# Redistributing the mixing pieces of later token tiles over the expert stages of a hybrid layer

### Which function is being tuned?

```python
q = jnp.einsum('bsd,de->bse', h, w_query)...          # 8 heads x 2 halves
scores = jnp.einsum('bshpd,hpnd->bshpn', q, sub_keys)
s_top, i_top = lax.top_k(scores, 16)                  # then top 16 of the 256 sums
expert = i1 * N_KEYS + i2                             # 128 experts per token
gates = jax.nn.softmax(best, axis=-1)
def block(xt, et, gt):                                # 128 tokens
    u = jnp.take(expert_u, et, axis=0)                # 128 x 128 rows of 4 KB
    act = gelu(jnp.einsum('tkd,td->tk', u, xt)) * gt
    return jnp.einsum('tk,tkd->td', act, jnp.take(expert_v, et, axis=0))
```

### Which lines change?

In the first V stage three early pieces of tile 2 are left of seven. In the first mixed stage tile 2 does the rest, and of tile 3 only pieces 0 to 11 (FRONT) instead of 0 to 22 and 31 to 36. In the loop a stage of tile t now carries pieces 12 to 36 (BACK) and the tail of tile t + 1, and FRONT of tile t + 2; before, it carried the tail of t + 1 and 0 to 36 of t + 2. The stage of tile 6 gets BACK of tile 7. SyncE's loads follow that order: two slices of the output weights, the store, then the other slices. The weights of the last four late projection units, and the copy of part of the query weights to DRAM, are issued by SyncE instead of ScalarE, ahead of the last slice of tile 1's output weights; the order of the late units changes.

```diff
-TENSOR_AT[35], TENSOR_AT[48], TENSOR_AT[49], SCALAR_AT[39] = 70, 88, 89, 76
+TENSOR_AT[35], TENSOR_AT[48], TENSOR_AT[49], SCALAR_AT[39] = 72, 86, 88, 76
-EARLY_MIX = phase(range(7), [69, 71, 76, 79, 79, 84, 85])
-EARLY_MIX_PE = phase(range(7), [70, 70, 82, 84, 90, 92, 94])
-EARLY_MIX_ACT = phase(range(7), [70, 72, 83, 84, 90, 92, 94])
-LATE_MIX = phase(list(range(7, 23)) + list(range(31, 37)),
-                 [1, 2, 4, 5, 7, 8, 10, 11, 12, 13, 15, 15, 16, 17, 18, 20, 25, 26, 27, 28, 29, 30])
-LATE_MIX_PE = tensor_phase(LATE_MIX, **route_phase(21, 2), n35=31)
-NEXT_MIX = phase(list(range(23)) + list(range(31, 37)),
-                 [31, 33, 34, 35, 36, 37, 38, 39, 40, 41, 43, 44, 45, 46, 47, 48, 49, 51, 51, 53, 55, 56, 57,
-                  61, 61, 63, 63, 63, 63])
-NEXT_MIX_PE = tensor_phase(NEXT_MIX, **route_phase(59, 2))
-FIRST_TAIL = phase(range(37, 50), [33, 34, 38, 40, 42, 44, 46, 48, 50, 52, 54, 60, 61])
-FIRST_TAIL_PE = {48: 60, 49: 62}
-MIX = phase(list(range(23)) + list(range(31, 37)),
-            [7, 9, 11, 13, 15, 17, 19, 21, 23, 25, 27, 29, 31, 33, 35, 36, 37, 39, 39, 41, 43, 45, 47,
-             53, 55, 57, 59, 61, 63])
-MIX_PE = tensor_phase(MIX, **route_phase(49, 1))
-TAIL = phase(range(37, 50), [1, 3, 10, 14, 18, 20, 22, 26, 28, 30, 32, 50, 52])
-TAIL_PE = {48: 51, 49: 54}
+EARLY_MIX = phase(range(3), [69, 88, 90])
+EARLY_MIX_PE = phase([0, 2, 3], [88, 92, 94])
+EARLY_MIX_ACT = phase(range(3), [88, 89, 92])
+LATE_MIX = phase(list(range(4, 23)) + list(range(31, 37)),
+                 [0, 2, 4, 6, 7, 9, 10, 12, 13, 15, 16, 17, 18, 20, 20, 21, 22, 23, 25, 30, 31, 32, 33, 34, 35])
+LATE_MIX_PE = tensor_phase(LATE_MIX, **route_phase(26, 2), n35=36)
+FIRST_TAIL = phase(range(37, 50), [36, 37, 39, 40, 41, 43, 44, 46, 47, 49, 50, 57, 58])
+FIRST_TAIL_PE = {48: 53, 49: 60}
+NEXT_FRONT = phase(range(12), [35, 38, 40, 42, 44, 46, 48, 50, 53, 56, 60, 62])
+NEXT_FRONT_PE = tensor_phase({n: half for n, half in NEXT_FRONT.items() if n < 11})
+BACK = phase(list(range(12, 23)) + list(range(31, 37)), [9, 11, 12, 13, 14, 15, 15, 16, 19, 20, 21, 25, 26, 27, 28, 29, 30])
+BACK_PE = phase([11, 12, 13, 15, 16, 18, 19, 20, 22, 35] + list(range(23, 31)),
+                [8, 10, 12, 13, 15, 16, 18, 16, 22, 31, 23, 23, 24, 24, 25, 25, 26, 26])
+BACK_ACT = phase([14, 15, 20, 21, 22], [13, 14, 19, 20, 22])
+TAIL = phase(range(37, 50), [32, 34, 36, 37, 38, 40, 41, 42, 44, 46, 47, 53, 54])
+TAIL_PE = {48: 51, 49: 55}
+FRONT = phase(range(12), [31, 33, 35, 37, 39, 43, 45, 49, 51, 55, 57, 61])
+FRONT_PE = tensor_phase({n: half for n, half in FRONT.items() if n < 11})
-LATE = [c for c in range(2, NCHUNK) if c not in CONVS]
+LATE = [18, 19, 20, 21, 2, 3, 4, 5]
...
             if i + 4 < len(LATE):
-                late_weights(act, i + 4)
+                act.sem_inc(p_late_free, 1)
...
-                def more_loads(t):
+                def first_slices():
+                    for k in range(2):
+                        sp.wait_ge(b_wo_free1 if k % 2 else b_wo_free0, 1)
+                        sp.sem_inc(b_wo_free1 if k % 2 else b_wo_free0, -1)
+                        sp.dma_start(wo[k % 2], wo_v[k]).then_inc((b_wo1 if k % 2 else b_wo0), 16)
+
+                def more_loads(t, first=0):
...
                     sp.dma_start(h1n[:, :], wo_v[KD - 1]).then_inc(b_wo_last, 16)
+                    if isinstance(t, int) and t == 1:
+                        keep()
+                        for i in range(4, len(LATE)):
+                            sp.wait_ge(p_late_free, 1)
+                            sp.sem_inc(p_late_free, -1)
+                            late_weights(sp, i)
                     sp.wait_ge(b_wo_free0, 1)
                     sp.sem_inc(b_wo_free0, -1)
                     sp.dma_start(wo[0], wo_v[KD - 2]).then_inc(b_wo0, 16)
...
                 with sp.Fori(0, T - 4) as t:
+                    first_slices()
+                    store(t)
+                    more_loads(t + 3, 2)
                     loads(t + 4)
-                    store(t)
-                    sp.sem_inc(b_pr_free, 1)
-                    more_loads(t + 4)
...
                         if ahead > 0:
+                            at(BACK, half, t + 1)
                             at(TAIL, half, t + 1)
                         if ahead > 1:
-                            at(MIX, half, t + 2)
+                            at(FRONT, half, t + 2)
```

More of the change, by code:

```diff
@@ L238, in build @@
         p_stored = [sem(f"p_stored{u}") for u in range(2)]
+        p_late_free = sem("p_late_free")
         s_keys = sem("s_keys")
@@ L376, in dve_unit, with late_weights @@
             dve.sem_inc(p_psfree[u], 1)
-        def late_weights(act, i):
+        def late_weights(engine, i):
             for at, src in columns_of(LATE[i]):
-                act.dma_start(late_wbuf[:, i % 4, :, at:at + src.shape[2]], src).then_inc(p_w[i % 4], 16)
+                engine.dma_start(late_wbuf[:, i % 4, :, at:at + src.shape[2]], src).then_inc(p_w[i % 4], 16)
         def late_pe(pe, i):
@@ L801, in build @@
         b_pre_in = sem("b_pre_in")
-        b_pr_free = sem("b_pr_free")
         b_pr_done = sem("b_pr_done")
@@ L952, in more_loads @@
                     sp.dma_start(pre[:, :], h_dram[t]).then_inc(b_pre_in, 16)
-                    for k in range(KD - 2):
+                    for k in range(first, KD - 2):
                         if k == 4 and streamed(t):
@@ L967, in more_loads, with keep @@
                     sp.dma_start(wo[0], wo_v[KD - 2]).then_inc(b_wo0, 16)
+                def keep():
+                    sp.wait_ge(s_folded, 1)
+                    sp.sem_inc(s_folded, -1)
+                    sp.dma_start(w_dram[:, :], wq[:, KD - 1, :]).then_inc(w_stored, 16)
                 def store(t):
@@ L980, in _ @@
                     loads(t)
-                    more_loads(t)
+                    if t < 3:
+                        more_loads(t)
                 with sp.Fori(0, T - 4) as t:
+                    first_slices()
+                    store(t)
+                    more_loads(t + 3, 2)
                     loads(t + 4)
-                    store(t)
-                    sp.sem_inc(b_pr_free, 1)
-                    more_loads(t + 4)
-                for t in range(T - 4, T - 1):
+                first_slices()
+                store(T - 4)
+                sp.sem_inc(t_free, 1)
+                more_loads(T - 1, 2)
+                for t in range(T - 3, T - 1):
                     store(t)
@@ L1417, in segment @@
                                 at(TAIL_PE, half, t + 1)
+                                at(BACK_PE, half, t + 1)
                             if ahead > 1:
-                                at(MIX_PE, half, t + 2)
+                                at(FRONT_PE, half, t + 2)
                         weighted(t - 1, s)
@@ L1422, in segment @@
                             if ahead > 0:
-                                piece(35, t + 1)
+                                pe.wait_ge(b_vnew, 1)
                             norm_rows(2, t_ln)
@@ L1462, in _ @@
                         at(FIRST_TAIL_PE, half, 2)
-                        at(NEXT_MIX_PE, half, 3)
+                        at(NEXT_FRONT_PE, half, 3)
                     if s % 2:
@@ L1587, in fold_in @@
                     nc.scalar.copy(turned_query[:, u % 2, :, :], acc_ps[:, 0:512].rearrange("p (k n) -> p k n", n=P)).then_inc(w_xc, 1)
-                def keep():
-                    act.dma_start(w_dram[:, :], wq[:, KD - 1, :]).then_inc(w_stored, 16)
                 def rows_ahead():
@@ L1655, in segment @@
                     norm()
[L1656 to L1659, removed]
                     for s in range(USEG):
@@ L1663, in segment @@
                                 at(TAIL, half, t + 1)
+                                at(BACK_ACT, half, t + 1)
+                                if BACK_ACT[22] == half:
+                                    act.wait_ge(b_hx_free, 1)
+                                    act.sem_inc(b_hx_free, -1)
+                                    rows_ahead()
                             if ahead > 1:
-                                at(MIX_PE, half, t + 2)
+                                at(FRONT_PE, half, t + 2)
                         if 4 <= s <= 24 and s % 4 == 0:
@@ L1699, in _ @@
                         fold_out(4 * PH - 1)
-                        act.wait_ge(s_folded, 1)
-                        act.sem_inc(s_folded, -1)
-                        keep()
                     if s - 1 in LATE_SLOTS:
@@ L1896, in piece @@
                         dve.sem_inc(b_root_in, 1)
-                        dve.wait_ge(b_pr_free, 1)
-                        dve.sem_inc(b_pr_free, -1)
                         pad()
@@ L2237, in segment @@
                         if ahead > 0:
+                            at(BACK, half, t + 1)
                             at(TAIL, half, t + 1)
                         if ahead > 1:
-                            at(MIX, half, t + 2)
```

(4 more changed lines are left out.)

### Where does the old version spend its time?

One profiled execution on the slowest core, in us unless ns is written; L12 is line 12 of the kernel. 1 busy time (PEld: TensorE's weight loads), 2 busy tenths in 40 slices (PEclk: granted clock), 3 DMA queues, 4 the chain that ended last, 5 costly groups with the idle time before them and its releaser, 6 DMA issues. The chain is left out here.

```text
span 3501.0 us, 34501 instructions
## 1 busy us (share of the span) xinstructions
PE 2112.6 (60%) x9905; PEld 1053.2 (30%) x9905; DVE 2149.4 (61%) x6670; ACT 384.3 (11%) x701; POOL 2102.2 (60%) x2079
## 2 busy tenths in 40 slices
PE   6899968866756756565756465647564333433355
PEld 4665746424324323222422141214221000100011
DVE  3343567676676788578856885688567655545400
ACT  2232133111010010002000110011001000000000
POOL 1000045575743667677767776777677777777675
PEclk9999979878776868776877687758785566556678
DMA  8514267998976989999999999999999999999998
GB/s 274 169 44 132 59 234 274 322 341 306 395 268 213 351 336 408 404 408 392 401 405 405 386 404 406 401 384 397 409 409 381 403 399 409 394 409 409 382 404 336
DMA packets 412550, 1195.92 MB, mean 342 GB/s; under 512 B 58993, under 2 KB 135106, under 8 KB 410434
## 3 DMA queue, kind: packets, MB, share of 16 engines
q0 software_dynamic: 294912, 1073.87, 79.0%
q1 hardware_dynamic: 39970, 75.66, 6.0%
q10 hardware_dynamic: 77472, 44.08, 4.4%
HBM read 1172.46 MB, written 21.00 MB: 341 GB/s over the span
## 5 line engine op out<-in xcount | busy, mean ns | idle before, releaser
L998 POOL DMA_INDIRECT U<-in_expert_u,eidx x1024 | 1056.5, 1032 | 506.8 <-issue 279.4
L1380 PE MATMUL bank<-V,ZH 128*32 128x512 f32 x3712 | 716.8, 912 | 987.4 <-DMA V<-in_expert_v,eidxT 965.3
L2159 DVE CUSTOM_DVE_ANT_0 U<-U,h1c 128x512 f32<-128x512 f32 x1368 | 875.5, 690 | 548.4 <-DMA U<-in_expert_u,eidx 518.1
L1006 POOL DMA_INDIRECT V<-in_expert_v,eidxT x832 | 844.3, 1015 | 327.3 <-issue 229.6
L1380 PEld LDWEIGHTS bank<-V,ZH 128*32 128x32 f32 x3712 | 143.2, 144 | 1458.4 <-issue 1457.7
L2148 DVE CUSTOM_DVE_ANT_0 U<-U,h1c 128x1024 f32<-128x1024 f32 x256 | 303.9, 1225 | 69.2 <-DMA U<-in_expert_u,eidx 53.4
L310 PE MATMUL bank<-V,U 128*128 128x387 f32 (+2 forms) x928 | 276.9, 458 | 10.7 <-PEq L308 10.6
L1028 POOL COPY eidx<-eidx_n 128x128 uint32<-128x128 uint32 x8 | 3.2, 402 | 413.1 <-POOLq L1027 413.1
L310 PEld LDWEIGHTS bank<-V,U 128*128 128x128 f32 x928 | 178.4, 195 | 99.6 <-issue 21.0
L1185 PE MATMUL bank<-wq,arena 128*128 128x512 f32 x400 | 186.0, 613 | 8.9 <-PEq L1308 8.9
L372 DVE SCALAR_TENSOR_TENSOR U<-bank,U 128x384 f32<-128x384 f32 (+3 forms) x108 | 61.8, 572 | 127.3 <-DVEq L367 116.7
(11 more groups left out here) (308 smaller groups left out, 2719.5 us busy)
## 6 DMA issues: line engine op xcount, KB each, us to landing
arena<-in_w_out SPq DMA_DIRECT2D x56, 512.0 KB, 7.8
U<-in_w_in ACTq DMA_DIRECT2D x36, 512.0 KB, 3.9
U<-in_expert_u,eidx POOLq DMA_INDIRECT x1024, 9.5
V<-in_expert_v,eidxT POOLq DMA_INDIRECT x928
raw<-proj_dram SPq DMA_DIRECT2D x8, 1344.0 KB, 32.5
wq<-in_w_query SPq DMA_DIRECT2D x4, 2048.0 KB, 15.3
proj_dram<-U ACTq DMA_DIRECT2D x35, 192.0 KB, 1.9
arena<-w_dram SPq DMA_DIRECT2D x6, 1024.0 KB, 7.9
```

What stands on the lines that cost most here:

```text
L998: pool.indirect_dma_start(U[:, c % NU, :], None, expert_u[0], rows(ap=eidx[:, e, c:c + 1], axis=0)).then_inc(g_u[c % NU], 16)
L1006: pool.indirect_dma_start(V[:, c % NV, :], None, expert_v[0], rows(ap=eidxT[:, e, token:token + 1], axis=0)).then_inc(g_v[c % NV // 2], 16)
L1380: last = nc.tensor.matmul(acc_ps[NSTEP * j:NSTEP * j + NSTEP, 512 * n:512 * n + 512], Zb[:, at - i:at - i + NSTEP], buf[j][:, 512 * n:512 ...
L2159: ins = nc.vector.tensor_tensor_reduce(out=U[:, c % NU, lo:lo + D // 2], in0=U[:, c % NU, lo:lo + D // 2], in1=rows[:, lo:lo + D // 2], sc ...
```

### What were the times without the change?

| | |
|---|---|
| median of 3 runs | 3501.67 us (3494.9 to 3508.56) |
| profiled execution | 3502.8 us |
| its span | 3501.0 us |
| PE / DVE / ACT / POOL busy | 2112.6 / 2149.4 / 384.3 / 2102.2 us |
| DMA | 1195.92 MB, mean 342 GB/s |

### Did it help?

The edit cost 1.5% of the run time.

The changed kernel takes 3557.89 us (median of 8 runs) against 3505.54 us of the kernel before; the ratio is 1.0152, 95% interval 1.0136 to 1.0168. It is slower by 52 us. The profiled executions have spans of 3548.1 and 3501.0 us, 47 us apart.

A forecast was written before the change was run, and what follows sets the result against it. The prediction took the DMA engines to bound settled mixed stages, and VectorE, mostly waiting for TensorE, the first mixed stage. Gains of 40 and 7 us less 12 made 35: 3465 us, range 3420 to 3510.

The forecast's parts named there:

- by a few us, four times: Settled loop stages: tail and front together in halves 31 to 47 may make VectorE fall behind a few us, four times.
- took off 12 us: Costs elsewhere, 12 us in all: VectorE falling behind in the settled stages, and BACK in the next-to-last mixed stage.
- 258 us of VectorE work in 358, so slack: Settled mixed stage: DMA engines full at 401 GB/s, VectorE has slack, busy 258 us in 358.
- the strongest way to the other side: Four settled stages each lose 12 us and late weights delay tile 1: near 3525 us; slower outcomes together 0.14.
- A queue on the late weights that delays tile 1: SyncE: last slice of output weights, queued behind the late units' weights, delays tile 1; no separate size.
- The prediction put 8 us on this: Next-to-last mixed stage (tile 6) gets BACK: 337 us towards 345, traffic that another stage no longer has.
- to give back 40 us: First mixed stage: gives back about 40 us as 17 of tile 3's 29 mixing pieces leave it.
- The prediction's three terms: First mixed stage: late part with top-k 30 us, waits 25 leave; tile 2's pieces 4 to 6 come in, some 15.
- to give back 5 to 10 us: First V stage, 355 GB/s for 91 us: can give back 5 to 10 us, tile 1's indices being ready sooner.

### Why was the prediction wrong?

The forecast was 3465 us, faster by about 40; the kernel became slower by 52 (3505.54 to 3557.89 us).

**Main cause: in each loop stage the change packs VectorE's mixing work into the later part of the stage, and there VectorE can't keep up with the gathers.** A loop stage gathers U rows of one tile and V rows of the tile before, and is cut into 64 halves. The tables now put the top-k, the tail and the front of the next tile one behind another from half 25 on, where they used to be spread over the whole stage, while VectorE has no piece at all in halves 0 to 8. Over 125 us of the third loop stage VectorE is busy for 111.5 us without any wait over 0.4 us, GpSimd waits 20.2 us for buffers for U rows, which VectorE's dot products free, and the DMA engines move 340 GB/s, where the kernel before moves 403. The four loop stages grow by 65.0 us; in the three behind the first, the settled ones, they grow by 19.3, 18.6 and 22.7, and GpSimd's wait for those buffers by 20.5, 21.1 and 20.2. It is shown from two sides. The same 15.4 us of extra VectorE work lengthened a loop stage by 16.8 us when put into the crowded halves (39 to 46), and by 1.9 us when put into the empty ones (0 to 7). And with nothing changed but the places of the top-k, the tail and the front, the loop stages fell from 1500.4 to 1448.3 us and the wait for U buffers to the 2 to 5 us of before; the kernel took 3504.26 us, ratio 1.0004 (0.9993 to 1.0016), so that it was no longer slower.

**The step that failed is the price of that crowding.** The prediction saw tail and front together in halves 31 to 47 and took it for a lag "by a few us, four times"; it took off 12 us for this and for the stage of tile 6 together. It was 16 us a stage on the mean of the four, and about 20 in the three settled ones. The first grew by 4.4 us only, since it also lost work: tile 3's top-k used to run there, and VectorE's busy time in it fell from 272.5 to 256.6 us. The prediction judged the stage by its sum (258 us of VectorE work in 358, so slack), and a sum is no evidence for a stretch of a third of the stage. Slack in the empty halves is not saved up for the crowded ones, as the two places of the extra work show; the eight U buffers between the engines are 8 of a stage's 128 blocks, an estimated 22 us of a stage of 356. The prediction also left the top-k out of the crowd: respacing the tail and the front alone brought back 31 us, loosening the top-k as well another 21. It did name this event as the strongest way to the other side, with 12 us a stage and 3525 us, and gave all slower outcomes 0.14. A queue on the late weights that delays tile 1 was part of that rival, and it did not come: from tile 0's indices to the product of its activations with the gates it took 276.3 us before and 275.5 after, and tile 1's indices came 351.0 us behind tile 0's, where it had been 367.4.

**A moved load cost more than was put on it.** Tile 7's back part brings its loads (output weights, part of the query weights, residual) into the stage behind the loop, which gathers the U rows of tile 6 and had no room for them: it ran at 398 GB/s before. The prediction put 8 us on this, with the remark that another stage no longer has that traffic. The stage is longer by 16.2 us, at 398 GB/s on the mean again. SyncE's transfers in it went from 0.52 to 5.24 MB, and these 4.7 MB at 398 GB/s are 12 us. The Trainium skill, page "DMA: Bandwidth & Descriptors", section "Issuing engines are not separate DMA queues", says that transfers started by SyncE, ScalarE or GpSimd run on the same 16 DMA engines and interleave. The trace agrees: the stage grew by no less than the transfer time of SyncE's 4.7 MB. With the loop respaced 13.0 us of the 16.2 stayed (350.1 us against 337.1). No run moved the load alone, so the 12 us are worked out from bytes and rate. The stage that lost traffic, the first mixed one (376 x 304 = 114.3 MB before, 355 x 306 = 108.6 after), had no use for it, since it runs at 306 GB/s, far from the limit.

**The gain was there, at half the size in the stage named.** The first mixed stage (U rows of tile 1, the rest of tile 0's V rows) was to give back 40 us and gave 20.9. The prediction's three terms were 30 us of work and 25 of waits that leave, 15 that come in. With three early pieces of tile 2 brought in from the V stage, and nothing else changed, the stage grew from 375.7 to 397.2 us, so what comes in costs 21.5; from there to the changed kernel's 354.8 it is 42.4, so what leaves, together with the wider spacing and the new order of the loads, is worth 42 and not 55. The waits were sized about right: from the one run to the other all of VectorE's waits but those for rows fell from 98.8 to 72.8 us. The term that was mis-sized is the work. VectorE's busy time fell by 9.0 us (273.4 to 264.4), because the top-k of tile 3, counted as leaving this stage, had been running behind its end (from 1208 us, with the stage over at 1202). It left the first loop stage instead, where VectorE's busy time fell by 15.9 us. Together these are 25 us, as much as the same late pieces added for tile 7 to the stage of tile 6 (207.6 to 232.8 us). All this is read from single traces: in the traces of the changed kernel and of its four variants, which share the tables of these two stages, the V stage took 351.0 to 357.9 us and the first mixed stage 354.8 to 360.4.

**The V stage's gain is no gain by itself.** The first V stage, ahead of the first mixed one, was to give back 5 to 10 us, and the time from tile 0's indices to tile 1's did become 16.4 us shorter. But with this part of the change alone that stage is 21.9 us shorter, the next 21.5 us longer, and the kernel takes 3506.26 us against 3505.03. GpSimd's wait for U buffers in the next stage grew from 99.0 to 119.0 us: the pieces moved from one stage to the other took their time with them.

The Trainium skill, page "Perfetto Trace Analysis", section "Optimization Strategy", says that the same gap repeating on an engine that should be saturated can mean too few buffers for the next tile. The trace agrees on the symptom (GpSimd's 20.2 us at the U buffers), but the runs show another cure, with the buffers as they are: an even spacing of the reader's other work.

What stays open: respaced, the kernel is only as fast as before, because what the first two stages and the first loop stage give back (14.3, 17.4 and 9.6 us) is spent again in the three settled loop stages (6.2, 5.4 and 10.9 us longer than before) and in the stage of tile 6 (13.0). What is left in the settled stages points to VectorE's lateness by another way. In the third one a twelfth of 30 us still runs at 332 GB/s; there GpSimd waits 4.5 us for a buffer for V rows, which TensorE frees, and TensorE has, shortly before, stood 11.7 us inside a piece of the next tile's front, waiting for VectorE's part of it. This is read from one trace; no run took that wait away. The new order of SyncE's loads was in all runs of the changed kernel, and none tests it by itself. Nor was it tried whether a schedule that keeps the first mixed stage's gain and uses halves 0 to 8 is faster than the kernel before.

### What carries over to other kernels?

When work is moved under a transfer-bound loop, compare it with the slack where it lands, in windows far shorter than the stage, and not with the stage's mean: here the same 15.4 us of VectorE work cost 16.8 in one place and 1.9 in another. How short such a window has to be was not tested; the time that the buffers can bridge is a natural first guess. Expect a load that is moved from a stage with idle DMA engines to one with full ones to cost its whole transfer time, though total traffic is the same: 4.7 MB were 12 of 16 us here. And a stage made shorter by handing its work to the next is a gain only if the next is bound by something else; move that part alone to see it (21.9 us shorter, then 21.5 longer). Last, a stage bounded by GpSimd's steps need not hold the work that VectorE's table puts into it: look in the trace where the work ran before taking it off.

### What did the runs show of the hardware?

VectorE was at its limit at 89% busy (111.53 of 125 us): of the 13.5 us that are left, its list of waits has 7.6, in gaps of up to 0.4 us that the profile books on VectorE's own queue, and the rest is not in the list. With the top-k, the tail and the front respaced, 111.75 of 125 us went with 384 GB/s, so busy share does not tell a stretch that starves the gathers from one that nearly keeps up; the count of dot products does, 84 against 92. The stretch of the respaced kernel (busy time of PE, PEld, DVE, ACT and POOL with counts, then PEclk, DMA share and GB/s):

```profile
2081.00:2206.00 125.00, 67.71 (x333) 35.89 (x337) 111.75 (x420) 15.72 (x36) 92.44 (x93) 0.66 0.99 384
```
